# Last stage of a two-block transformer: where the convolution's transposes and two residual sums stand

## The edit

Two moves, no work added or removed. In the loop of the last stage `turn(it + 1)` stands behind the whole first unit of the down-projection. At entry, VectorE's four sums are divided: two come before the sixth weight remainder and the first tile's split, two behind them.

```diff
-        def row_unit(pe, n0, it, ahi, alo, base, start, stop, between=None):
+        def row_unit(pe, n0, it, ahi, alo, base, start, stop):
             s = slot(n0)
             pe.wait_ge(s_lo, RING + n0 + 1 + RING * it)
             for i in range(2):
                 last = mm3([ps[:, base + i], ps[:, base + 2 + i]], ahi, alo, s, i, start, stop)
-                if i == 0 and between is not None:
-                    between()
             last.then_inc(s_used, 1)
...
             def body(it, start):
                 pe.wait_ge(s_htl, b + 2 * it + 2)
-                if early and not start:
-                    row_unit(pe, n0 + 8, it, thi[:, 0], tlo[:, 0], Y, start, False, lambda: turn(it + 1))
-                else:
-                    row_unit(pe, n0 + 8, it, thi[:, 0], tlo[:, 0], Y, start, False)
-                    turn(it + 1)
+                row_unit(pe, n0 + 8, it, thi[:, 0], tlo[:, 0], Y, start, False)
+                turn(it + 1)
                 row_unit(pe, n0 + 9, it, thi[:, 1], tlo[:, 1], Y, False, False)
...
-        def add_dve(dve, yt, last):
+        def add_dve(dve, yt, last, mid=None):
             for idx in range(4):
+                if idx == 2 and mid is not None:
+                    mid()
                 c = slice((idx % 2) * 512, (idx % 2 + 1) * 512)
                 y_bank(dve, yt, last, idx)
                 nc.vector.tensor_tensor(h[:, idx // 2, c], h[:, idx // 2, c], ps[:, Y + idx], ALU.add).then_inc(s_src, 1)
...
-            for j in range(6):
+            for j in range(5):
                 lo(dve, n["out2"] + RING + j)
-            add_dve(dve, 7, n["out2"] + 7)
-            split_dve(dve, 11, gainB(B_FFN), 0, 0)
+
+            def first_tile():
+                lo(dve, n["out2"] + RING + 5)
+                split_dve(dve, 11, gainB(B_FFN), 0, 0)
+            add_dve(dve, 7, n["out2"] + 7, first_tile)
             next_dve(dve, 11, gainB(B_FFN), n["out2"] + 7)
             conv_ffn_dve(dve, steps)
```

## What the kernel has to compute

```python
x = x + jnp.einsum('bsd,de->bse', merged, w_out[l])
h2 = rms_norm(x, ffn_norm_g[l])
up = jnp.einsum('bsd,df->bsf', h2, w_ffn_up[l])
u, g = jnp.split(up, 2, axis=-1)
g = causal_depthwise_conv(g, ffn_conv_w[l], ffn_conv_b[l])      # 3 taps along the tokens
x = x + jnp.einsum('bsf,fd->bsd', jax.nn.silu(g) * u, w_ffn_down[l])
```

## Where the time went without the edit

| | us |
|---|---|
| median of 3 runs | 1411.9 |
| the three runs | 1410.58 to 1412.84 |
| profiled execution | 1412.99 |
| its span | 1411.2 |
| TensorE (PE) busy | 1387.1 (98%) |
| VectorE (DVE) busy | 874.5 (62%) |
| ScalarE (ACT) busy | 752.6 (53%) |
| last stage, 1390 to 1411: PE busy | 18.05 of 21 |

### Its profile

One profiled execution on the slowest core, in us unless ns is written; L12 is line 12 of the kernel. 1 busy time (PEld: TensorE's weight loads), 2 busy tenths in 40 slices (PEclk: granted clock), 3 DMA queues, 4 the chain that ended last, 5 costly groups with the idle time before them and its releaser, 6 DMA issues.

```text
span 1411.2 us, 20415 instructions
## 1 busy us (share of the span) xinstructions
PE 1387.1 (98%) x6556; PEld 1146.9 (81%) x6556; DVE 874.5 (62%) x1231; ACT 752.6 (53%) x1292; POOL 108.6 (8%) x168
## 2 busy tenths in 40 slices
PE   8999999999999999999999899999999999999999
PEld 6888878878888888888887788888888898788887
DVE  5555566777555566555666865555667876575564
ACT  6444465566444465444555765444555565565553
POOL 2322210011001000000010000000013000000000
PEclk9999999999999999999999999999999999999999
DMA  8966747315655647556555337656575523555551
GB/s 273 253 207 195 223 129 255 111 46 180 207 181 191 203 136 228 184 188 192 180 196 185 99 118 225 191 186 201 178 224 164 173 67 111 185 184 181 182 180 50
DMA packets 192565, 248.43 MB, mean 176 GB/s; under 512 B 17127, under 2 KB 130035, under 8 KB 192384
## 3 DMA queue, kind: packets, MB, share of 16 engines
q1 hardware_dynamic: 189472, 243.40, 54.8%
q0 software_dynamic: 2928, 4.31, 1.3%
q10 hardware_dynamic: 112, 0.05, 0.0%
HBM read 244.40 MB, written 1.18 MB: 174 GB/s over the span
## 4 chain that ended last, share of the span: by engine, by line
PE 94%; DVE 3%; ACT 2%; issue 1%; DMA 0%; ACTq 0%; DVEq 0%
PE ps L287 25%; PE ps L289 25%; PE ps L288 25%; PE ps L317 2%; PE ps L324 2%; PE ps L314 2%; PE ps L672 1%; PE ps L904 1%; PE ps L376 1%; PE ps L339 1%; PE ps L378 1%; PE ps L377 1%; ACT whi L272 1%; DVE wlo L280 1%; PE ps L1274 1%
## 5 line engine op out<-in xcount | busy, mean ns | idle before, releaser
L280 DVE TENSOR_TENSOR wlo<-raw,whi 128x1024 fp32r<-128x1024 f32 x450 | 546.6, 1226 | 351.5 <-ACT whi L272 350.9
L272 ACT CAST whi<-raw 128x1024 fp32r<-128x1024 f32 x450 | 468.9, 1051 | 324.4 <-PE ps L289 314.3
L287 PE MATMUL ps<-whi,xhi 128*128 128x512 f32 x1196 | 470.9, 394 | 0.3 <-DVE xlo L482 0.3
L289 PE MATMUL ps<-whi,xlo 128*128 128x512 f32 x1196 | 466.8, 390 | 0.0
L288 PE MATMUL ps<-wlo,xhi 128*128 128x512 f32 x1196 | 466.3, 390 | 0.0
L289 PEld LDWEIGHTS ps<-whi,xlo 128*128 128x128 f32 x1196 | 224.9, 188 | 47.3
L287 PEld LDWEIGHTS ps<-whi,xhi 128*128 128x128 f32 x1196 | 225.3, 188 | 46.3 <-issue 0.5
L288 PEld LDWEIGHTS ps<-wlo,xhi 128*128 128x128 f32 x1196 | 225.4, 188 | 45.9
L287 PE MATMUL ps<-whi,thi 128*128 128x512 f32 x384 | 153.8, 401 | 0.0
L289 PE MATMUL ps<-whi,tlo 128*128 128x512 f32 x384 | 150.2, 391 | 0.0
L288 PE MATMUL ps<-wlo,thi 128*128 128x512 f32 x384 | 149.7, 390 | 0.0
(11 more groups left out here) (209 smaller groups left out, 1239.0 us busy)
## 6 DMA issues: line engine op xcount, KB each, us to landing
raw<-in_ffn_wg_dram SPq DMA_DIRECT2D x176, 256.0 KB, 2.9
raw<-in_ffn_wu_dram SPq DMA_DIRECT2D x176, 256.0 KB, 3.1
raw<-in_ffn_wd_dram SPq DMA_DIRECT2D x176, 256.0 KB, 3.0
raw<-in_w_ffn_up_dram SPq DMA_DIRECT2D x88, 256.0 KB, 3.6
raw<-in_w_in_dram SPq DMA_DIRECT2D x80, 256.0 KB, 3.4
raw<-in_diff_w_in_dram SPq DMA_DIRECT2D x48, 256.0 KB, 3.2
raw<-in_na_w_in_dram SPq DMA_DIRECT2D x48, 256.0 KB, 3.2
raw<-in_w_ffn_down_dram SPq DMA_DIRECT2D x44, 256.0 KB, 3.2
```

The lines of the kernel that those rows point to most:

```text
L272: nc.scalar.copy(whi[:, s], raw[:, s]).then_inc(s_hi, 1)
L280: nc.vector.tensor_tensor(wlo[:, s], raw[:, s], whi[:, s].bitcast(F32), ALU.subtract).then_inc(s_lo, 1)
L287: nc.tensor.matmul(outs[t], ahi[:, c], whi[:, s, i], start=start, stop=False)
L289: last = nc.tensor.matmul(outs[t], alo[:, c], whi[:, s, i], start=False, stop=stop)
```

## Measured

The edit hardly moved the run time (-0.31%).

The changed kernel took 1408.23 us (median of 7 runs, 1405.82 to 1409.72) against 1412.02 us (7 runs, 1410.58 to 1412.84). The ratio is 0.9969, 95% interval 0.996 to 0.9979: faster by 0.3%, or 1407.6 us if the ratio is laid on the 1412.02. The medians are 3.8 us apart, the ratio stands for 4.4, and the means (1407.56 and 1412.02) differ by 4.5, since three of the seven executions of the changed kernel ended at 1405.8 to 1405.9. The profiled execution took 1408.91 us, span 1407.1 us. Both traces have 20,415 instructions.

A forecast was written before the change was run, and what follows sets the result against it. TensorE, busy for 98% of the span, was taken as the bound, so only its waits or work ahead of the final output count. Terms: 1.8 + 1.7 less 0.65, about 2.9 us, to 1409.0 us; range 1407.9 to 1410.6.

The forecast's parts named there:

- its three terms: Last stage: 1.8 us gained at entry, 1.7 us gained in the loop, 0.65 us lost in the last pass.
- a gain above and one below 0.2%: Whole kernel: faster by over 0.2% had chance 0.52, within 0.2% 0.46, slower 0.02.
- Entry of the last stage: Before the first transposes of h: two sums fit VectorE's idle time, TensorE's wait goes, 1.7 to 1.9 us.
- Loop: Transposes behind the whole unit no longer wait for the copy: 0.21 us in nine passes, 8 x 0.21 = 1.7 summed.
- The last pass: At the loop's end: transposes end 1.14 us later, delaying the convolution chain; final matmuls start about 0.65 us later.
- The strongest way to a slower kernel: In every pass: later convolution holds back weight splitting, 1.14 us in nine passes, ending near 1420 us; slower 0.02.
- the sum's silent one: Ahead of the last stage: unstated assumption that both kernels take the same time there; no size given.

The follow-up runs named there:

- two series of the changed kernel: Both moves against the kernel before, run twice: 7 runs, median 1408.23 us, ratio 0.9969; again 11 runs, median 1408.29 us, ratio 0.9973.
- three variants: Against the kernel before: entry's move alone 1410.42 us; loop's move alone 1411.79 us; both moves with the last pass's transposes in the middle 1409.60 us.

## Review

### Why the prediction was right or wrong

The main cause of the gain is that TensorE no longer waits where the last stage begins. Two residual sums on VectorE, which TensorE's first transposes of h need, stood behind the remainder of a weight block that was itself waiting for ScalarE's rounding; done first, they fit into VectorE's idle time. The distance between the matmuls on both sides of the first transposes of h fell from 2.50 to 0.59 us, and with this move alone the kernel was 1.94 us faster at equal clock (+- 0.36), of 3.12 us (+- 0.32) for the whole change.

The forecast was 1409.0 us with a range down to 1407.9. The median was 1408.23, within it, but the ratio of 0.9969 makes 1407.6 us of the 1412.02 before, below it. So the way of the change was right and its three terms held to about 0.1 us, while the size was missed at the fast end. The forecast held a gain above and one below 0.2% for about equally likely; the interval of the ratio, 0.996 to 0.9979, lies wholly on the side of the larger gain.

- Entry of the last stage. The forecast was that the two sums fit into idle time of VectorE and TensorE's wait goes, worth 1.7 to 1.9 us, 1.8 in the sum: 1.91 us in the traces. The reading was right, the sum took a little too little. The steps behind it held too: the other two sums, now behind the split of the first tile, end 2.5 us before anything reads them.
- Loop. The forecast was that transposes behind the whole unit no longer wait for ScalarE's copy, worth 0.21 us in each of nine passes, of which eight stand in the sum: 0.22 measured. The order alone is not what does it: the pass ahead of the loop has it in both kernels and still shows a wait of 0.47 us, since ScalarE starts the copy later there. The bracket in front of the transposes said 0.42 and would have doubled the term; comparing the distance between matmuls with a place that doesn't wait gave the right size.
- The last pass. The forecast was that a later convolution holds up the final matmuls and gives 0.65 us back: 0.58 in the traces. With the last pass alone put back in its old order the kernel ended 0.7 us earlier at equal clock, and 0.63 us earlier in the trace. It was foreseen that not the whole delay of the chain (1.14 us) would be paid, since the final matmuls had started 0.6 us after their data were ready. The trace shows what filled that time, which the forecast did not name: a batch of filler matmuls (from 1401.10 us) that stood ahead of them in TensorE's order.
- The strongest way to a slower kernel was a later convolution that holds back the splitting of weights in every pass. It did not happen, and for a stronger reason than the idle time that the forecast named: the convolution did not move against the loop at all. Before, ScalarE's first convolution step waited 1.44 us for a small copy of the taps on VectorE, behind the remainder of a weight block; now it waits 1.44 us for the transposes, which end at about the moment when the copy would be done. In the second pass it starts at 1255.83 us, before at 1258.85: 3.02 us earlier, and 1.08 + 1.91 = 2.99 us is what TensorE had gained up to there. In the ninth pass it starts 4.51 us earlier (1376.42 against 1380.93), and seven passes more at 0.22 us make 4.53. Only the last pass, which has no weight block left to split, shows the delay.
- The step that failed is the sum's silent one: that everything ahead of the change takes the same time in both kernels, and with it the width of the range. The profiled executions reached the entry between 1206.8 and 1209.3 us, after the same instructions. This goes with TensorE's clock: around 765 to 815 us, where attention leaves the engine partly idle, it is granted less than full speed once, twice or three times. Over 85 executions 0.001 of mean clock went with 0.96 us. The two series of the changed kernel had a mean clock of 0.9986 and 0.9982, the 33 executions of before 0.9976; 0.6 to 1.0 thousandths times 0.96 is 0.6 to 1.0 us that a comparison of times shows beside the 3.1. The forecast's terms give 2.9, the traces 3.0 to 3.1 for the change itself, and the ratio 4.4. Of these 4.4, 3.1 and 1.0 account for 4.1, and the 0.3 that is left is within the uncertainty of the fit. For the first series itself this is an estimate, since the clock of the seven executions of before beside it is not on record.

Whether the change had a part in the better clock is open. It acts 400 us later, and the same kernel had 3 of 7 executions at full clock once and 1 of 11 the other time, which speaks for chance. So do the six traces: the kernel with the loop's move alone and both traces of the changed kernel have two falls, the kernel before and the one with its last pass in the old order three, the one with the entry's move alone one, and the number follows how early in the stretch from 765 to 770 us the first fall comes. Against it, the three variants had a lower mean clock (0.9966 to 0.9972) than the changed kernel. What sets the moment of the first fall was not tested.

The Trainium skill, page "TensorE: Matmul & The Clock Gate", section "What's actually happening", says that the clock has two states, 1.2 and 2.4 GHz, chosen by how busy the engine has recently been, and that the moment of a change differs from run to run. The traces agree as far as they go: each fall begins in a stretch of 5 us with TensorE busy 3.2 to 3.6 us, and a stretch of that kind (785 to 790 us, busy 3.20 in both) brought a fall in one trace (0.85) and none in another (1.00). The means between 0.68 and 0.94 are mixtures of the two states: from 769 to 770 us, within the first fall of the kernel before, the granted clock is 0.50.

### What to carry to other kernels

Look, on an engine that serves several others, for short work that the bottleneck waits for and that stands behind longer work which itself waits; move it into the idle time in front, and only as far as its inputs are ready. Price a wait by the distance between the bottleneck's instructions on both sides, against a place in the same trace where nothing is waited for, not by the idle bracket. Where the last turn of a loop has another critical chain than the others (here the convolution, no longer hidden behind the next chunk's matmuls), it may want another order: that was worth 0.6 us beside the change's 3.0. And when a change is worth 0.2%, read each execution's granted clock beside its time, or compare the stretch of the trace that the change can reach. In two traces of the changed kernel that stretch agreed to 0.01 us, while the medians put the kernel with its last pass in the old order 1.3 us behind the changed one, which it beats by 0.6 us in the stretch.

### What the runs showed of the hardware

- A wait cost a little more than the late start: in the loop the first transpose began 0.39 instead of 0.23 us after the matmul before, 0.16 us late, but the distance across the eight transposes grew by 0.21 us. Where nothing was waited for, the first weight load began 0.22 us ahead of its transpose (1227.95 and 1228.17 us); where it was waited for, both are listed at one time (1237.43). That this makes the other 0.05 us is likely, and no run shows it.
- A program on one core, with TensorE busy 98% of the span, still has executions from 1408.9 to 1414.3 us (before, 33 runs), and their mean granted clock goes from 1.000 to 0.995 with it. The profiled execution with one fall of the clock between 765 and 815 us reached the entry of the last stage at 1206.8 us, the three with two at 1208.2 to 1208.8, the two with three at 1209.3: 1.4 to 2.0 us for the second fall, 0.5 to 1.1 for the third. The slope makes 1.2 us of each (an estimate: 0.96 us for each 0.001 of the about 0.0012 of mean clock that one fall takes, by the profiled clocks of 0.999, 0.998 and 0.996).
- Within a stretch at a granted clock of 1.00, the two profiled executions of the changed kernel agreed to 0.01 us over 196 us.
